# Stick-breaking loop in a new order, and the gated delta rule's vectors rebuilt on two alternating sets of PSUM banks

## The edit

In the stick-breaking loop all three busy engines get a new order within a pair. TensorE issues the next pair's further logits between the two first sums; VectorE's order is rebuilt and the counters split in two; ScalarE makes the further weights before the next pair's middle steps. The ahead product 0, with its scaling and copy, moves from the third pair to the last. In the sample stage the gates are computed on all partitions (the weight tile repeats the gate columns), split there into rounded and residual parts, and GpSimd squares the keys. In the vectors stage the gate matmuls use these fp32r parts and a selector of 128 rows and always go to banks 0 to 3, while the norms' sums go to banks 4 to 7; the order interleaves both, keys before queries. The raw sums are copied out of PSUM and the differences are taken by whole-width operations; a bound by a mask replaces the masking of the decay matrix behind. The wait at the start of the inverses moves into its fill. Cross attention's own functions are the same in both kernels.

```diff
@@ unit_inverses: tensor @@
-                self.after(pe, act=1, dve=1)
                 for g in range(groups):
                     fill(pe, g, 2 * g)
...
@@ stick_prompt: tensor @@
                 for p in range(pairs):
                     for y in range(2):
                         sums_further(p, y)
-                    for y in range(2):
-                        sums_first(p, y)
+                    sums_first(p, 0)
                     if p + 1 < pairs:
                         logits_further(p + 1)
-                    else:
+                    sums_first(p, 1)
+                    if p + 1 == pairs:
+                        self.ahead.product(pe, 0, 3)
                         pe.wait_ge(self.weights_ready.sem, self.weights_ready.at(3 * p + 1))
                     if p:
                         pe.wait_ge(self.vector_out2.sem, self.vector_out2.at(p))
                     outputs(p, (0,)).then_inc(self.tensor_out2.sem, 1)
                     if p + 2 < pairs:
                         logits_first(p + 2)
-                    elif p + 1 < pairs:
-                        self.ahead.product(pe, 0, 3)
                 self.scores_ready.count += 4 * pairs
                 self.tensor_out.count += 4 * pairs
...
@@ stick_prompt: vector @@
                     else:
                         ins = nc.vector.tensor_scalar(nz[y][:, 0:T], z(0, p, y), bias, -1.0, ALU.add, ALU.mult)
                     self.dve.step(ins)
+                    if x and p and y:
+                        dve.wait_ge(self.tensor_out.sem, self.tensor_out.at(4 * p))
                     self.dve.tell(self.log_stay(nz[y][:, span(x)], ls(x, p, y))[0](), self.exponent_ready)
 
                 def second(x, p, y):
                     dve.wait_ge(self.scalar_out.sem, self.scalar_out.at(nth(x, p, y)))
-                    self.dve.tell(self.log_stay(nz[y][:, span(x)], ls(x, p, y))[2](), self.vector_out)
+                    self.dve.tell(self.log_stay(nz[y][:, span(x)], ls(x, p, y))[2](), self.vector_out if x else self.first_stays)
 
                 def keep(p):
                     if not p:
 
                 first(1, 0, 0)
                 first(1, 0, 1)
+                second(1, 0, 0)
                 first(0, 0, 0)
-                second(1, 0, 0)
                 second(1, 0, 1)
                 first(0, 0, 1)
                 second(0, 0, 0)
                 second(0, 0, 1)
-                for y in range(2):
-                    first(0, 1, y)
-                for y in range(2):
-                    second(0, 1, y)
-                for p in range(1, pairs):
-                    if p == 2:
-                        self.ahead.scaled(dve)
-                    first(1, p, 0)
-                    first(1, p, 1)
-                    keep(p - 1)
-                    second(1, p, 0)
-                    second(1, p, 1)
-                    if p + 1 < pairs:
-                        for y in range(2):
-                            first(0, p + 1, y)
-                        for y in range(2):
-                            second(0, p + 1, y)
+                for p in range(pairs - 1):
+                    first(0, p + 1, 0)
+                    first(0, p + 1, 1)
+                    second(0, p + 1, 0)
+                    first(1, p + 1, 0)
+                    first(1, p + 1, 1)
+                    second(1, p + 1, 0)
+                    second(0, p + 1, 1)
+                    second(1, p + 1, 1)
+                    keep(p)
+                self.ahead.scaled(dve)
                 keep(pairs - 1)
 
             @block.gpsimd
@@ stick_prompt: scalar @@
                 for p in range(pairs):
-                    if p:
+                    for y in range(2):
+                        weights_further(p, y)
+                    if p + 1 < pairs:
                         for y in range(2):
-                            middle(1, p, y)
-                    if p + 1 == pairs:
-                        self.ahead.kept(act, 0, 3)
-                    if p + 1 < pairs:
-                        middle(0, p + 1, 0)
-                    weights_further(p, 0)
-                    if p + 1 < pairs:
-                        middle(0, p + 1, 1)
-                    weights_further(p, 1)
+                            middle(0, p + 1, y)
                     for y in range(2):
                         weights_first(p, y)
+                    if p + 1 < pairs:
+                        for y in range(2):
+                            middle(1, p + 1, y)
+                self.ahead.kept(act, 0, 3)
         self.ends(pe=(self.tensor_out2, self.tensor_out2.count), act=(self.weights_ready, self.weights_ready.count), dve=(self.vector_out2, self.vector_out2.count), pool=(self.pool_out, self.pool_out.count))
...
@@ stick_sample: gpsimd @@
                 self.pool.tell(nc.gpsimd.memset(wz, 0.0), self.pool_out)
+                pool.wait_ge(self.keys_used.sem, self.keys_used.at(1))
+                k, squares = c[:, DK:DK + 4], self.cut(self.S_SQUARES, 4, N)
+                for x in range(0, 4, 2):
+                    self.pool.tell(nc.gpsimd.tensor_tensor(squares[:, x:x + 2], k[:, x:x + 2], k[:, x:x + 2], ALU.mult), self.pool_out)
 
@@ stick_sample: vector, at its end @@
                 self.dve.tell(ins, self.vector_out)
+                self.dve.step(nc.vector.tensor_copy(self.selector, self.cst[:, SEL_AT:SEL_AT + 4 * P]))
+                dve.wait_ge(self.scalar_out2.sem, self.scalar_out2.at(1))
+                for x, source in enumerate((gs, beta)):
+                    parts, own = self.gate_parts[x], self.cst[:, EVEN_BLOCKS_AT + x:EVEN_BLOCKS_AT + x + 1]
+                    self.dve.step(nc.vector.tensor_scalar(parts, source, own, None, ALU.mult))
+                    self.dve.tell(nc.vector.scalar_tensor_tensor(parts[64:P], source[64:P], own[64:P], parts[64:P].bitcast(F32),
+                                                                 ALU.mult, ALU.subtract), self.vector_out)
 
...
@@ delta_vectors; the lines it replaces stand in the kernel above @@
+        gates, sums = self.ps[:, 0:4, 0:HALF], self.ps[:, 4:8, 0:HALF]
+
+        def spread(x, kind):
+
+            for h in range(2):
                 for s, (lo, hi) in enumerate(self.SPANS):
+                    ins = nc.tensor.matmul(self.ps[:, 2 * h + s, 0:HALF], self.selector[:, (2 * x + h) * P:(2 * x + h + 1) * P],
+                                           self.gate_parts[kind][:, lo:hi], start=True, stop=True)
+            ins.then_inc(self.tensor_out.sem, 1)
+
+        def norm_sums(squares):
+            for m, (h, (lo, hi)) in enumerate((h, span) for h in range(2) for span in self.SPANS):
+                ins = nc.tensor.matmul(self.ps[:, 4 + m, 0:HALF], self.const("ones"), squares[:, h, lo:hi], start=True, stop=True)
             ins.then_inc(self.tensor_out.sem, 1)
...
@@ delta_vectors: scalar @@
+                def kept(n):
+                    act.wait_ge(self.tensor_out.sem, self.tensor_out.at(1 + 2 * n))
+                    self.act.tell(nc.scalar.activation(self.eight(half(eg, n)), gates, ACT.Copy), self.scalar_out)
+
+                def log(t, n, step):
+                    act.wait_ge(self.tensor_out.sem, self.tensor_out.at(step))
+                    self.act.tell(nc.scalar.activation(self.eight(half(t, n)), sums, ACT.Ln, bias=self.eps), self.scalar_out)
+
+                def root(t, n):
+                    self.act.tell(nc.scalar.activation(half(t, n), half(t, n), ACT.Exp, scale=-0.5), self.scalar_out)
+
+                def exp_difference(n):
                     act.wait_ge(self.vector_out.sem, self.vector_out.at(2 + n))
                     self.act.tell(nc.scalar.activation(dm[:, :, 2 * n:2 * n + 2], dm[:, :, 2 * n:2 * n + 2], ACT.Exp),
                                   self.scalar_out)
+                kept(0)
+                log(r[1], 0, 2)
+                kept(1)
+                exp_difference(0)
+                log(r[1], 1, 4)
+                root(r[1], 0)
+                root(r[1], 1)
+                exp_difference(1)
+                log(r[0], 0, 6)
+                root(r[0], 0)
+                for t in (col[:, 2], col[:, 3], eg):
+                    self.act.step(nc.scalar.activation(t, t, ACT.Exp))
+                log(r[0], 1, 8)
+                root(r[0], 1)
+                self.ahead.kept(act, 3, 3)
@@ delta_vectors: gpsimd @@
+                    self.pool.tell(nc.gpsimd.tensor_tensor(half(sq[0], x), half(q, x), half(q, x), ALU.mult), self.pool_out)
@@ delta_vectors: tensor @@
+                self.after(pe, dve=1)
+                spread(0, 0)
+                self.after(pe, act=1, pool=1)
+                pe.wait_ge(self.vector_out.sem, self.vector_out.at(1))
+                norm_sums(half(sq[1], 0))
+                pe.wait_ge(self.scalar_out.sem, self.scalar_out.at(1))
+                spread(1, 0)
+                pe.wait_ge(self.scalar_out.sem, self.scalar_out.at(2))
+                norm_sums(half(sq[1], 1))
```

(139 more changed lines are left out.)

20 lines of the change are left out of this document (4 added, 16 removed).

## The computation

```python
def stick_breaking(q, k, v, bias, q_offset):      # 8 heads of 64
    ...
        z = jnp.einsum('bqhd,bkhd->bhqk', qblk, kf) * scale + bias[None, :, None, None]
        log_stay = jnp.where(causal, jax.nn.log_sigmoid(-z), 0.0)
        later = lax.cumsum(log_stay, axis=3, reverse=True) - log_stay
        wts = jnp.where(causal, jnp.exp(jax.nn.log_sigmoid(z) + later), 0.0)
        return jnp.einsum('bhqk,bkhd->bqhd', wts, vf)

def delta_rule(q, k, v, g, beta, s0):             # 4 heads of 128, chunks of 128
    # q and k come in l2-normed; g = -exp(a) * softplus(da + dt), beta = sigmoid(db)
    G = jnp.cumsum(gc, axis=-1)
    dmat = jnp.exp(jnp.where(incl, G[..., :, None] - G[..., None, :], -jnp.inf))
    kk = jnp.einsum('nbhtd,nbhsd->nbhts', kc, kc)
    a_mat = jnp.where(strict, bc[..., :, None] * kk * dmat, 0.0)
    tv = lax.linalg.triangular_solve(a_mat + I, bc[..., None] * vc, ...)
    ...
```

## Baseline

| What | Value |
| --- | --- |
| median of three runs | 2054.99 us |
| profiled execution, its own time | 2050.99 us |
| span of its profile | 2049.0 us |
| TensorE busy (share of the span) | 1953.4 us (95%) |
| VectorE busy | 1181.3 us (58%) |
| ScalarE busy | 488.0 us (24%) |
| GpSimd busy | 229.0 us (11%) |
| chain that ended last, by engine | PE 83%, DVE 9%, ACT 3%, issue 2% |
| of it, projections (PE, line 602) | 62% |

### Its profile

One profiled execution on the slowest core, in us unless ns is written; L12 is line 12 of the kernel. 1 busy time (PEld: TensorE's weight loads), 2 busy tenths in 40 slices (PEclk: granted clock), 3 DMA queues, 4 the chain that ended last, 5 costly groups with the idle time before them and its releaser, 6 DMA issues.

```text
span 2049.0 us, 39390 instructions
## 1 busy us (share of the span) xinstructions
PE 1953.4 (95%) x17453; PEld 1823.5 (89%) x17453; DVE 1181.3 (58%) x1476; ACT 488.0 (24%) x820; POOL 229.0 (11%) x215
## 2 busy tenths in 40 slices
PE   8999889989999999999999988888899999999999
PEld 8998768878969999999999975587888699999999
DVE  6885675477546555554467447554864565555532
ACT  2322543242232111110022045444322321111000
POOL 1210131022102000001110011031321010000000
PEclk9999998999999999999999999889999999999999
DMA  5222320025452222232222232302355422222321
GB/s 211 83 83 76 101 76 3 2 105 191 155 232 91 93 92 92 92 109 87 82 86 93 82 127 90 125 15 88 141 188 207 184 93 93 92 91 96 101 98 56
DMA packets 55278, 215.38 MB, mean 105 GB/s; under 512 B 6770, under 2 KB 9458, under 8 KB 48626
## 3 DMA queue, kind: packets, MB, share of 16 engines
q1 hardware_dynamic: 55154, 213.59, 30.4%
HBM read 198.07 MB, written 15.50 MB: 104 GB/s over the span
## 4 chain that ended last, share of the span: by engine, by line
PE 83%; DVE 9%; ACT 3%; issue 2%; DMA 1%; POOL 1%; SPq 0%; DVEq 0%; ACTq 0%; POOLq 0%
PE ps L602 62%; PE ps L304 2%; PE ps L889 2%; PE ps L2495 1%; PE ps L1935 1%; PE ps L1928 1%; DVE w_lo L575 1%; PE ps L1325 1%; PE ps L2884 1%; DMA h<-in_mem_k 1%; DVE mx_lo L675 1%; PE ps L2466 1%; DVE w_hi L573 1%; POOL spare L982 1%; PE ps L2132 1%
## 5 line engine op out<-in xcount | busy, mean ns | idle before, releaser
L602 PE MATMUL ps<-mx_hi,w_hi 128*128 128x260 f32 x2560 | 519.1, 284 | 8.5 <-DVE w_lo L575 7.5
L602 PE MATMUL ps<-mx_hi,w_lo 128*128 128x260 f32 x2560 | 516.4, 283 | 0.0
L602 PE MATMUL ps<-mx_lo,w_hi 128*128 128x260 f32 x2560 | 515.9, 283 | 0.0
L602 PEld LDWEIGHTS ps<-mx_hi,w_hi 128*128 128x128 f32 x2560 | 396.2, 189 | 10.7 <-DVE w_lo L575 7.5
L602 PEld LDWEIGHTS ps<-mx_hi,w_lo 128*128 128x128 f32 x2560 | 395.6, 189 | 0.0
L602 PEld LDWEIGHTS ps<-mx_lo,w_hi 128*128 128x128 f32 x2560 | 394.6, 189 | 0.0
L573 DVE CAST w_hi<-w 128x1024 fp32r<-128x1024 f32 (+1 forms) x240 | 181.9, 758 | 284.2 <-PE ps L602 274.5
L575 DVE TENSOR_TENSOR w_lo<-w,w_hi 128x1024 fp32r<-128x1024 f32 (+1 forms) x240 | 310.4, 1294 | 8.2
L602 PE MATMUL ps<-hid_hi,w_hi 128*128 128x260 f32 x704 | 141.8, 283 | 0.0
L602 PE MATMUL ps<-hid_hi,w_lo 128*128 128x260 f32 x704 | 141.7, 283 | 0.0
L602 PE MATMUL ps<-hid_lo,w_hi 128*128 128x260 f32 x704 | 141.3, 282 | 0.0
(11 more groups left out here) (517 smaller groups left out, 2641.2 us busy)
## 6 DMA issues: line engine op xcount, KB each, us to landing
w<-in_w_gu SPq DMA_DIRECT2D x88, 512.0 KB, 3.6
w<-in_w_in SPq DMA_DIRECT2D x56, 512.0 KB, 3.7
w<-in_w_down SPq DMA_DIRECT2D x32, 704.0 KB, 4.0
w<-in_w_xkv SPq DMA_DIRECT2D x32, 512.0 KB, 3.7
scr<-in_mem_k SPq DMA_DIRECT2D x10, 1024.0 KB, 7.6
scr<-in_mem_v SPq DMA_DIRECT2D x10, 1024.0 KB, 19.8
w<-in_w_out SPq DMA_DIRECT2D x16, 512.0 KB, 6.8
w<-in_w_xq SPq DMA_DIRECT2D x16, 512.0 KB, 4.5
```

The lines of the kernel that those rows point to most:

```text
L602: ins = nc.tensor.matmul(self.ps[:, 2 * (o % 2) + s, 0:b - a], w[:, k, :], v[:, x, a:b], start=first, stop=last)
```

## A guess before measuring

Projections on TensorE fill most of the span; the change acts in some 125 us where TensorE waits for VectorE and ScalarE. Loop 8 plus vectors 13 is 21 us off 2055, so 2034 us, between 2025 and 2045.

## Timing with the edit

The kernel now needs 1.1% less time.

The changed kernel took 2033.32 us, the median of four runs (2028.83 to 2036.19), against 2052.91 us (2050.78 to 2059.64) for four runs of the kernel before: a ratio of 0.9894 with a 95% interval of 0.9871 to 0.9916, 19.6 us less.

The account below looks back on a forecast made before the run.

Parts of the forecast that it names:

- The loop: Stick-breaking loop: period from some 17.5 to about 14.5 us, 12 us saved in all, net 8 after the moved product.
- The ahead product at the tail: End of the stick-breaking loop: the product of 3.72 us moves from a gap to the tail and lies bare there.
- The vectors: Delta vectors: first VectorE work of the inverses about 20.5 us after the stage's start instead of 33.6, 13 us saved.
- The size of a spread: Delta vectors: a gate spread of 3.83 us should take some 1.2 with four fp32r matmuls at 284 ns each.
- GpSimd's squares: Sample stage: the extra VectorE and GpSimd work should hide behind its value matmuls.
- The way to not faster: VectorE holds the loop near 17 us, products lie bare, gate splits delay vectors: 5 us or less, 2050 us; within 0.5% 0.09.

## Review

### Why the prediction was right

The prediction was 2034 us, between 2025 and 2045; the kernel took 2033.32 us. The main cause is the one that it named: two serial stretches between projections, in which engines wait for each other, became shorter, the stick-breaking loop by 9.6 us (71.84 to 62.29) and the delta rule's vectors by 13.0 (35.35 to 22.40). Each of the two stands alone: with the loop alone the ratio was 0.9936, with the vectors alone 0.9929, with both 0.9894.

That the time came out within a microsecond is in part luck. The saving was forecast at 21 us and measured at 19.6; the time is nearer than the saving because the forecast was taken off 2055 us, where the kernel before took 2052.91 with its fourth run. And the saving is near because two errors met: the loop gave 1.6 us more than forecast, and the sample stage, taken to cost nothing, cost 2.8.

- **The loop, forecast at 8 us net.** Measured 9.6. It was said that further weights ahead of the middle steps, and logits one sum earlier, shorten the period from some 17.5 to 14.5 us. The period became 13.2 to 13.6 us, and the first pair's phase lost 5.1 us (20.1 to 15.0) instead of 4. With ScalarE's old order put back alone the loop took 78.9 us, more than before the change; with TensorE's old order put back alone it took 67.1. So the new orders of the other engines gain nothing without ScalarE's, and the earlier logits are worth 4.8 us on top. The prediction named both and weighed neither; VectorE's order was not put back alone.
- **The ahead product at the tail, forecast to lie bare with 3.72 us.** Right: 3.45 us of it stand on the chain ahead of the last outputs, and the phase from the last pair's logits to the copy grew from 17.8 to 20.6 us.
- **The vectors, forecast at 13 us.** Measured 13.0. The order and the wide operations make VectorE's work one string of 19 us nearly without a gap, from 1304.6 us to the inverses at 1324.2 us, and TensorE stays just ahead of it. With the old four-row gate matmuls put back alone, the way from the transposes to the inverses grew by 6.4 us (22.40 to 28.84), half of the gain. The matmuls' own length is not all of it: the wide operations then wait for what TensorE makes (3.56 us at one place), while its clock is at the lower level. The order and the wide operations were not put back alone. Agreement to a tenth is luck here too: the spread was forecast too long, and the first whole-width difference took 2.88 us beside GpSimd's squares instead of the 1.23 of its twin, which was not foreseen.
- **The size of a spread, forecast as 3.83 us falling to 1.2.** The step was off in both numbers. In the kernel before, two spreads in a row took 4.06 us, so 2.0 each; the later ones took 3.83 at the clock's lower level. The granted clock was 0.50 from 1309.5 to 1326 us, a level to which it had fallen while those two spreads were still running; TensorE's idle time of 4.36 us came only after that. The new spread takes 0.75 us. A duration read at the lower clock had been taken for the instruction's own.
- **GpSimd's squares, forecast to hide behind the sample stage's value matmuls.** Wrong, by 2.8 us: the way from the loop's copy to the sample stage's last transposes grew from 17.04 to 19.87 us. Two VectorE operations of 128 columns on the chain took 1.44 and 2.03 us instead of 0.23 and 0.29, while GpSimd squared the keys beside them. With the squares started later both fell back to 0.23 and 0.29 us and the transposes came 2.9 us earlier; this is shown, not argued. The gain was not kept, since GpSimd's squares then held up the gates' splits, and the way from the transposes to the inverses grew by 4.3 us. The 2.8 us are the least that the traces show: in four other executions with the same sample stage the way to the transposes was 21.5 to 22.8 us, where TensorE ran part of it at the lower clock after a wait of some 3.05 us behind these operations; the changed kernel's own execution waited as long and kept the upper clock.
- **The way to not faster, a loop held near 17 us by VectorE's fixed order,** did not come about: the copy that VectorE makes at the end of each pair starts 1.9 us after the next pair's sums have begun, off the chain.

How much of the gain is TensorE's clock by itself can be told for the loop. Its granted clock rose from 0.93 to 1.00, but at nearly equal clocks, 0.98 in the run with the new vectors alone and 0.97 in the run with the new loop alone, the old loop took 70.56 us and the new one 62.28: 8.3 of the 9.6 us are left. For the vectors, where it rose from 0.67 to 1.00 over the first half, it stays open: no run has the old vectors at the upper clock.

### What to carry to other kernels

In a loop over several engines, look for the consumer whose operands are ready but whose turn in its engine's program has not come: here one pair of ScalarE steps in front of the weights cost more than the whole reorder brought. Read a TensorE duration together with the granted clock of its stretch before it goes into a sum, since at the lower level the same instructions took about twice as long here (a spread 3.83 us instead of 2.0). Work given to an idle GpSimd was not free here, because VectorE operations beside it were on the chain; when moving it, count what it meets at its new place.

### What the runs showed of the hardware

GpSimd and VectorE can hold each other up for whole instructions. In the changed kernel GpSimd squared the keys from 1289.26 to 1293.89 us, and the second of the two VectorE operations beside it ended at 1294.04, 0.15 us behind GpSimd. It went the other way too: the first of GpSimd's two squares began beside VectorE's scan and took 2.64 us, the second 1.92. The Trainium skill, "SBUF — State Buffer", section "Who interferes with whom", calls this an exclusive lock on a shared port pair and not a shared bandwidth; the trace agrees. It showed again in the vectors, where one whole-width difference took 2.88 us beside GpSimd's squares of the queries and its twin, with GpSimd idle, 1.23 us. Not every operation was held up: a VectorE addition that reads PSUM took 0.29 us beside the squares of the keys, as it did without them.

TensorE's clock fell while the engine was busy. With the four-row gate matmuls put back alone, its granted clock was 0.50, the lower level of 1.2 GHz, over six microseconds in which it was busy throughout; before them it had stood idle for 0.73 us and then run transposes, a spread of four rows and norm sums of 128 rows without a gap, and the clock fell during the norm sums, at about 1303.7 us. In the kernel before, it fell at about 1309.5 us, while two four-row spreads ran without a gap. With 128-row spreads in their place the changed kernel's clock stayed at 1.00. This view is of the run with the four-row matmuls put back (columns as above):

```profile
1306.00:1312.00 6.00, 6.00 (x14) 4.19 (x14) 2.37 (x4) 3.04 (x3) 0.00 (x0) 0.50 0.01 5
```

Whether the four rows are the cause was not isolated here.
